# Input projection of a decoder layer: V tiles among the turns of x, and another order of the weight groups

## What was changed

V's weights become group 0, loaded after the first two x tiles and split in two halves beside tiles 1 and 2. V tile t is multiplied after the turns of x tile t + 2, in banks 6 and 7. The groups then run xc, cg, bg, qa, kb, qb. Gain, squares, bias rows and U move from V's space into the first five tiles of `mixT`. The two steps of bias rows stand before tiles 5 and 7, not 2 and 5. K rows are turned after the first and the second tile of the last group, six and five of them, in two banks where four were used; the row buffer keeps four places.

```diff
-GROUPS = ("qb", "kb", "qa", "xc", "cg", "bg")
+GROUPS = ("xc", "cg", "bg", "qa", "kb", "qb")
...
+        early = mixT[:, 0:8 - CH, :].rearrange("p c t -> p (c t)")
+        norm_g, scratch = early[:, 0:D], early[:, D:2 * D]
...
-        W_GROUPS = GROUPS + ("v",)
-
-        BIAS_AFTER = (2, 5)
+        W_GROUPS = ("v",) + GROUPS
...
+        BIAS_AFTER = (5, 7)
+        SPLIT_V = (1, 2)
+        V_LAG = 2
...
-        K_AFTER = [[0, 1], [2, 3], [4, 5], [6, 7], [8], [9], [10], [], []]
...
+        K_AFTER = [[9, 10, 0, 1, 2, 3], [4, 5, 6, 7, 8], []]
+        K_ORDER = [m for part in K_AFTER for m in part]
...
+            sp.dma_start(x_tile[1], io["x"][1]).then_inc(x_loaded[1], 16)
+            load_w(0)
+            sp.dma_start(x_tile[2], io["x"][2]).then_inc(x_loaded[2], 16)
...
+            sp.wait_ge(projected, CH * (len(GROUPS) - 1))
+            load_bias(sp, io, keep, range(EARLY_BIAS))
+            for at, n in enumerate(K_ORDER):
+                kind, t = K_JOBS[n]
+                sp.wait_ge(k_copied, at + 1)
...
+            def copy_v(t):
+                act.wait_ge(v_made, t + 1)
+                nc.scalar.activation(V[0:tokens(t), t, :], bank[6 + t % 2][0:tokens(t), :], ACT.Copy).then_inc(v_copied, 1)
+
+            def copy_k(part):
+                for n in K_AFTER[part]:
+                    at = K_ORDER.index(n)
+                    kind, tile = K_JOBS[n]
+                    act.wait_ge(k_turned, at + 1)
+                    if at >= KR:
+                        act.wait_ge(k_stored[at % KR], 16 * (at // KR))
+                    c, m = (BW if kind == "b" else P), tokens(tile)
+                    nc.scalar.activation(k_rows[0:m, at % KR, 0:c], bank[6 + at % 2][0:m, 0:c], ACT.Copy).then_inc(k_copied, 1)
...
+                if t in SPLIT_V:
+                    split_w(0, (SPLIT_V.index(t),))
+                if t > V_LAG:
+                    copy_v(t - 1 - V_LAG)
...
+            def v_tile(t):
+                if t >= 2:
+                    pe.wait_ge(v_copied, t - 1)
+                pe.wait_ge(xT_rest_made, 2 * t + 2)
+                cols = slice(P * t, P * t + tokens(t))
+                for k in range(KD):
+                    if t == 0 and k % (KD // 2) == 0:
+                        pe.wait_ge(w_rest_made, 2 * k // KD + 1)
+                    for x, (wt, xt) in enumerate(((w_hi, xT_hi), (w_rest, xT_hi), (w_hi, xT_rest))):
+                        ins = nc.tensor.matmul(bank[6 + t % 2][0:tokens(t), :], xt[:, k, cols], w_tiles(wt, 0)[:, k, :],
+                                               start=(k == 0 and x == 0), stop=(k == KD - 1 and x == 2))
+                ins.then_inc(v_made, 1)
...
+                if t >= V_LAG:
+                    v_tile(t - V_LAG)
+            for t in range(TT - V_LAG, TT):
+                v_tile(t)
+
+            def turn_k(n):
+
+                at = K_ORDER.index(n)
+                kind, t = K_JOBS[n]
+                if at >= 2:
+                    pe.wait_ge(k_copied, at - 1)
...
+                if g == GROUPS[-1]:
+                    if j == 0:
+                        pe.wait_ge(last_copied, 1)
+                        pe.wait_ge(act_out, total(act_pieces, n - 1))
+                        pe.wait_ge(dve_out, total(dve_pieces, n - 1))
+                    for m in K_AFTER[j]:
+                        turn_k(m)
```

More of the change, by code:

```diff
@@ L136, in project_in @@
         smallT = p.sb("smallT", [P, CH, 19])
-        V_flat = V[:, :, :].rearrange("p t c -> p (t c)")
-        norm_g, scratch = V_flat[:, 0:D], V_flat[:, D:2 * D]
-        bias_out = [V_flat[0:n, 2 * D + GW * k:2 * D + GW * k + GW] for k, n in enumerate((A_H, B_H))]
+        early = mixT[:, 0:8 - CH, :].rearrange("p c t -> p (c t)")
+        norm_g, scratch = early[:, 0:D], early[:, D:2 * D]
+        bias_out = [early[0:n, 2 * D + GW * k:2 * D + GW * k + GW] for k, n in enumerate((A_H, B_H))]
         UW = 2 + SEQ + NB * (NT + 2)
-        U = V_flat[:, 0:CH * UW].rearrange("p (c t) -> p c t", c=CH)
+        U = early[:, 0:CH * UW].rearrange("p (c t) -> p c t", c=CH)
         KT_flat = KT[:, :, :].rearrange("p k t -> p (k t)")
@@ L211, in project_in @@
         WAITS = {"qa": 5, "v": 2}
+        BIAS_3 = 64
         def w_part(buf, n, c):
@@ L231, in _ @@
         def _(sp):
[L232 to L239, removed]
             def load_w(n):
                 g, s = W_GROUPS[n], n % 2
-                if n >= 2:
-                    sp.wait_ge(projected, CH * (n - 1))
+                if n == 2:
+                    sp.wait_ge(v_made, TT)
+                if n > 2:
+                    sp.wait_ge(projected, CH * (n - 2))
                 if g == "v":
@@ L260, in load_w @@
                     sp.dma_start(dst, io["w_in"][:, :, c:c + BW]).then_inc(w_loaded[s], 16)
+            sp.dma_start(x_tile[0], io["x"][0]).then_inc(x_loaded[0], 16)
+            sp.dma_start(norm_g[:, :], io["norm_mix"].partition_broadcast(P)).then_inc(g_loaded, 16)
+            sp.dma_start(x_tile[1], io["x"][1]).then_inc(x_loaded[1], 16)
+            load_w(0)
+            sp.dma_start(x_tile[2], io["x"][2]).then_inc(x_loaded[2], 16)
             for t in range(3, TT):
@@ L265, in _, with store_v @@
                 sp.dma_start(x_tile[t % 3][0:tokens(t), :], io["x"][t]).then_inc(x_loaded[t % 3], 16)
-                if t == 5:
-                    load_w(0)
-            load_w(1)
[L270 to L290, removed]
+                if t == 3:
+                    sp.dma_start(onehot, io["bias_rows"]).then_inc(small_loaded, 16)
+                    sp.dma_start(table[0:NBUCK, :], io["table"]).then_inc(small_loaded, 16)
+                    sp.dma_start(small[0:16, :], io["state_conv"]).then_inc(small_loaded, 16)
+                    sp.dma_start(small[16:19, :], io["conv_w"]).then_inc(small_loaded, 16)
+            load_w(1)
+            def store_v(t):
                 sp.wait_ge(v_copied, t + 1)
@@ L298, in _ @@
                     sp.dma_start(io["b_v_prompt"][t], V[:, t, P:VW]).then_inc(v_stored, 16)
[L299 to L304, removed]
+            for t in range(TT - V_LAG):
+                store_v(t)
+            for k, heads in enumerate(((0, A_H), (A_H, HEADS))):
+                sp.wait_ge(bias_act, k + 1)
+                sp.wait_ge(bias_dve, k + 1)
+                sp.dma_start(io["bias_row"][heads[0]:heads[1], :], bias_out[k][:, :]).then_inc(bias_stored, 16)
+            for t in range(TT - V_LAG, TT):
+                if t == TT - 1:
+                    load_w(2)
+                store_v(t)
+            sp.wait_ge(bias_stored, 32)
+            sp.dma_start(io["bias_copies"], io["bias_row"].unsqueeze(1).to_broadcast([HEADS, P, GW])).then_inc(bias_copied, 16)
+            for n in range(3, len(W_GROUPS)):
+                load_w(n)
+            sp.wait_ge(last_copied, 1)
+            sp.dma_start(io["conv_prompt"], conv_rows[0:2, :]).then_inc(conv_stored, 16)
+            sp.dma_start(io["conv_sample"], conv_rows[2:18, :]).then_inc(conv_stored, 16)
+            sp.wait_ge(bias_copied, 16)
+            sp.wait_ge(projected, CH * (len(GROUPS) - 1))
[3 more added lines that the diff above has]
+                sp.wait_ge(k_copied, at + 1)
+                rows = k_rows[0:tokens(t), at % KR, 0:BW if kind == "b" else P]
+                to = (io["b_k_sample"] if t == QT_N else io["b_k_prompt"][t]) if kind == "b" else \
+                    (io["a_k_sample"] if t == QT_N else io["a_k_prompt"])
+                sp.dma_start(to, rows).then_inc(k_stored[at % KR], 16)
             sp.wait_ge(conv_stored, 32)
@@ L336, in x_hi, with split_w @@
                                          ACT.Copy).then_inc(xT_hi_made, 1)
-            def split_w(n):
+            def split_w(n, parts=range(2)):
                 act.wait_ge(w_loaded[n % 2], w_count(n))
-                for c in range(2):
+                for c in parts:
                     nc.scalar.activation(w_part(w_hi, n, c), w_part(w, n, c), ACT.Copy).then_inc(w_hi_made, 1)
+            def copy_v(t):
[10 more added lines that the diff above has]
+                    nc.scalar.activation(k_rows[0:m, at % KR, 0:c], bank[6 + at % 2][0:m, 0:c], ACT.Copy).then_inc(k_copied, 1)
             act.wait_ge(const_ready, 2)
@@ L357, in _ @@
                     nc.scalar.activation(bias_out[k][:, 0:512], bank[4][0:(A_H, B_H)[k], :], ACT.Copy).then_inc(bias_act, 1)
+                if t in SPLIT_V:
+                    split_w(0, (SPLIT_V.index(t),))
+                if t > V_LAG:
+                    copy_v(t - 1 - V_LAG)
             x_hi(TT - 1)
-            split_w(0)
+            split_w(1)
+            for t in range(TT - 1 - V_LAG, TT):
+                copy_v(t)
             for n in range(CH * len(GROUPS)):
@@ L363, in _ @@
                     act.wait_ge(xT_rest_made, 2 * TT)
+                if g == "qa" and j == 0:
+                    act.wait_ge(last_picked, 1)
                 for i in act_pieces[g]:
@@ L375, in _ @@
```

(78 more changed lines are left out.)

## The computation

```python
qa, ka, va, qb, kb, vb, xc, bg, cg = split_in(rmsnorm(x, norm_mix) @ w_in)   # 1024 -> 2816 columns
up = pad(cg * xc)                       # prompt: two zero rows ahead; sample: state_conv ahead
oc = bg * causal_conv(up, conv_w)       # three taps
...                                     # attention over qa, ka, va and qb, kb, vb, with a bias table
state = (ka[:, S - la:], va[:, S - la:], kb[:, S - lb:], vb[:, S - lb:], up[:, -(CONV_WIDTH - 1):])
y = x + concat(oa, ob, oc) @ w_out
y = y + hier_moe(rmsnorm(y, norm_ffn), ...)
y = rmsnorm(y, norm_final)
```

## The kernel as it stood

| what | value |
|---|---|
| time, median of 3 | 1193.54 us (1193.3 to 1194.38) |
| profiled execution | 1193.65 us, span 1191.9 us |
| busy, TensorE / VectorE / ScalarE | 89% / 49% / 40% |
| mean granted TensorE clock | 0.94 |
| clock 10 to 20 us, 20 to 30 us, 30 to 44 us | 1.00, 0.54, 0.50 |
| TensorE busy 10 to 20 us, 20 to 30 us, 30 to 44 us | 6.95, 8.67, 5.51 us |
| last TensorE wait in 40 to 305 us | 5.4 us, for `w_rest` (VectorE), before the first group |
| first V tile copied out of PSUM | 264.06 us |
| first matmul of attention | 314.45 us |
| K row store, issue to landing | 2.0 us (median of 8) |
| load of one 384-column group | 7.1 us (median of 6, 1536 KB) |

### Its profile

One profiled execution on the slowest core, in us unless ns is written; L12 is line 12 of the kernel. 1 busy time (PEld: TensorE's weight loads), 2 busy tenths in 40 slices (PEclk: granted clock), 3 DMA queues, 4 the chain that ended last, 5 costly groups with the idle time before them and its releaser, 6 DMA issues. The chain is left out here.

```text
span 1191.9 us, 16318 instructions
## 1 busy us (share of the span) xinstructions
PE 1062.5 (89%) x5923; PEld 864.3 (73%) x5924; DVE 588.1 (49%) x972; ACT 470.9 (40%) x736; POOL 136.7 (11%) x133
## 2 busy tenths in 40 slices
PE   5799999999899998878999549999999999999960
PEld 3699999998556666546888438888887788888740
DVE  5411113420166653325334566665599976659634
ACT  6311111101366652324223223554378645546424
POOL 0000000000100000000000011312234332124220
PEclk8699999999789999998999759999999999999985
DMA  6125111222450007966322563678699966789438
GB/s 222 64 55 204 49 53 53 71 65 79 122 132 1 2 1 203 289 187 206 133 107 90 196 235 95 217 270 282 214 381 394 377 221 221 268 284 395 130 71 317
DMA packets 104161, 207.34 MB, mean 174 GB/s; under 512 B 12648, under 2 KB 47249, under 8 KB 104075
## 3 DMA queue, kind: packets, MB, share of 16 engines
q1 hardware_dynamic: 96764, 179.89, 42.8%
q0 software_dynamic: 7344, 26.74, 8.6%
HBM read 175.75 MB, written 36.55 MB: 178 GB/s over the span
## 5 line engine op out<-in xcount | busy, mean ns | idle before, releaser
L545 PE MATMUL bank<-xT_hi,w_hi 128*128 128x384 f32 (+1 forms) x432 | 95.4, 329 | 5.4 <-DVE w_rest L408 5.4
L545 PE MATMUL bank<-xT_rest,w_hi 128*128 128x384 f32 (+1 forms) x432 | 94.4, 327 | 0.0
L545 PE MATMUL bank<-xT_hi,w_rest 128*128 128x384 f32 (+1 forms) x432 | 94.3, 326 | 0.0
L1748 DVE TENSOR_TENSOR down_rest<-w_down,down_hi 128x2048 fp32r<-128x2048 f32 x32 | 71.9, 2288 | 20.7 <-ACT down_hi L1743 19.9
L1867 POOL DMA_INDIRECT x_rows<-y_out,out_id x24 | 58.5, 2437 | 188.1 <-DVE rows L1922 171.1
L1975 PE MATMUL gate<-gate_hi,rowsT_hi 128*128 128x512 f32 x192 | 77.1, 402 | 0.7 <-ACT rowsT_hi L1881 0.7
L1976 PE MATMUL gate<-gate_rest,rowsT_hi 128*128 128x512 f32 x192 | 77.6, 404 | 0.0
L545 PEld LDWEIGHTS bank<-xT_hi,w_hi 128*128 128x128 f32 x432 | 73.4, 190 | 5.6 <-issue 5.6
L2010 PE MATMUL y<-down_hi,hidT_hi 128*128 128x512 f32 x192 | 77.0, 401 | 0.0
L1976 PE MATMUL up<-up_rest,rowsT_hi 128*128 128x512 f32 x192 | 75.7, 394 | 0.0
L1975 PE MATMUL up<-up_hi,rowsT_hi 128*128 128x512 f32 x192 | 75.2, 392 | 0.0
(11 more groups left out here) (278 smaller groups left out, 2060.4 us busy)
## 6 DMA issues: line engine op xcount, KB each, us to landing
w_gate<-in_w_gate SPq DMA_DIRECT2D x16, 2048.0 KB, 12.6
w_up<-in_w_up SPq DMA_DIRECT2D x16, 2048.0 KB, 12.8
w_down<-in_w_down SPq DMA_DIRECT2D x16, 2048.0 KB, 14.2
stage<-in_w_in SPq DMA_DIRECT2D x6, 1536.0 KB, 7.1
k_cache<-in_cache_b_k SPq DMA_DIRECT2D x8, 768.0 KB, 10.1
bias_scratch<-bias_one_row SPq DMA_DIRECT2D x1, 5800.0 KB
mixT<-in_x_prompt SPq DMA_DIRECT2D x8, 512.0 KB, 4.1
x<-in_x_prompt SPq DMA_DIRECT2D x8, 512.0 KB, 4.0
```

Of the source, the lines that this page charges most:

```text
L545: ins = nc.tensor.matmul(bank[3 * (n % 2) + i][:, 0:m], w_tiles(wt, n // CH)[:, k, cols], xt[:, k, c:c + m], start=(k == 0 and x == 0), st ...
L1748: self.nc.vector.tensor_tensor(self.rest[which][half][:, k, :], self.raw[which][half][:, k, :], self.hi[which][half][:, k, :].bitcast(F32) ...
```

## On the chip

Change in run time: -1.1%.

The changed kernel took 1179.49 us (median of 4, 1177.97 to 1182.83) beside 1193.96 us for the kernel before on the same chip: ratio 0.9885, with a 95% interval from 0.9865 to 0.9905, so 11 to 16 us less. The profiled execution took 1180.3 us with a span of 1178.5 us, 13.4 us under the span before.

The account below looks back on a forecast made before the run. The prediction held that TensorE bounds the input projection from 44 us on, so only filling the first 44 us pays: 12 us gained, 3 us given back for K rows, net 9, lowered to 8.5, giving 1185 us, range 1180.5 to 1190.

Parts of the forecast that it names:

- the main mechanism: First 44 us, before the first weight matmul: V started early fills TensorE there; gain 12 us before the K rows.
- The start of V: Head of the kernel: weights land near 15 us, x tile 2 near 17 us, V tile 0 starts by about 21 us.
- The 0.5 us held back for a later start: Start of V: allowance for a later V start, lowering the net gain from 9 us to 8.5.
- That TensorE would not stall between V tiles: V tiles: each turn and V tile, over 6 us, outlasts ScalarE's 3.4 us per tile, so TensorE should stay busy.
- The price of turns and bias steps: Between 21 and 44 us: six turns of 1.09 us, two bias steps of 2.11 us, with small turns about 11 us.
- The handover to attention: Behind the input projection: no term of its own; stages behind were taken as shifted, not changed.
- The slow start: First 16 us at clock 0.87: about 2 us, only moved to V's first tile.
- K rows: K turns in batches of six and five over two banks: 1.5 us of waiting each, 3 us given back.
- The wait for a store: K row batches: from the fifth tile on, each also waits for a store, within the 1.5 us per batch.
- The rival of a late, slow V: V tiles: late x tiles, half clock through most V tiles, costing over 20 us, about 1203 us; chance of slower 0.04.

## Looking back

### Why the prediction came out too small

The change was forecast to save 8.5 us, to 1185 us with a range from 1180.5 us. It saved 14.5 us, to 1179.49 us, just under the range, and 12.8 us when measured again (1180.89 us, just inside it). The direction and the main mechanism were right. One term of the sum, what the turns and bias steps cost among V tiles, was mis-sized most, and two smaller ones were taken as nothing.

**Main cause.** V's nine tiles are multiplied while x is still being normed and turned. The first weight matmul stands at 21.03 us and not at 44.15 us, and TensorE waits for nothing from there until the K rows at 270 us. With V left as the first group but put behind all the turns, attention started at 317.9 us and the kernel took 1199.54 us; with V among the turns it was 301.2 us and 1180.89 us. The filling is thus worth 16.7 us by the start of attention, more than the change as a whole (13.1 us), because the rest of the change by itself costs time: without the filling attention starts 3.5 us later than in the kernel before (314.45 us).

**The start of V: right, and partly by luck.** V was forecast at 21 us from the rate at which the queues moved the x tiles and 2 MB of weights, and came at 21.03 us. The transfers were quicker than forecast: the weights were there at 13.72 us and not near 15 us, and ScalarE squared x tile 2 at 15.54 us, before the 17 us at which it was to arrive. The way from there to V was longer, 5.5 us in place of 4 us: VectorE first split half of the weights (15.67 us, 2.29 us long), and the turn of tile 2 at 19.41 us ran at half pace (1.97 us against 1.03 us later). The 0.5 us held back for a later start was not needed. That TensorE would not stall between V tiles was right.

**The price of turns and bias steps: the step that failed.** Six turns taken at 1.09 us each and two bias steps at 2.11 us each made, with the small turns, about 11 us to be paid out of the 23 us. From start to start of V's matmuls the trace shows 0.79, 0.79, 2.66, 0.80, 2.66 and 0.92 us (the third and fifth with a bias step, the last with the small turns), 8.6 us in all. Durations had been added that overlap their neighbours: a turn of duration 1.03 us moved its successor by 0.79 us. The bias steps were a little shorter too, 1.88 us each. Miss: 2.4 us.

**The handover to attention: not in the sum.** Before, the last V tile was copied (0.59 us) and its two stores were issued (0.47 and 0.60 us) before attention began, and TensorE stood for 2.45 us. Now the last tile belongs to the queries, whose copies take 0.82 us and which no store follows: 1.16 us. Miss: 1.3 us. No run changes this end alone, but when the K rows were put behind the last tile the gap grew to 3.2 us, so what stands last does bear on it.

**The slow start: not only moved.** It was taken as 2 us in either kernel. Before, the projection began at half pace, and its first tile took 13.7 us (44.15 to 57.88 us) against 11.8 us for the second: 1.9 us, as forecast. After, the projection has no such start, and V's first tile, with the start of V at 21.03 us and the next turn at 27.43 us, takes 6.40 us against 5.68 us for the second (28.22 to 33.90 us), so only 0.7 us is left. Of the 1.2 us won, 0.6 us is lost again in V and projection tiles that run slightly longer than before; why is not shown. Miss: 0.6 us net.

V's first matmuls of 512 columns start 0.42 us apart (21.61 to 22.03 us), and 0.23 us apart from 22.79 us on. The trace's first record of the granted clock, full speed (2.4 GHz), begins at 22.67 us; the pace ahead of it is that of the lower level, 1.2 GHz. The Trainium skill, page "TensorE: Matmul & The Clock Gate", section "Wait — 56ns, not 53.3ns?", gives 426.7 ns from start to start for 512 columns at 1.2 GHz, and 215.7 ns at 2.4 GHz. The trace agrees with the first; its 0.23 us, where nearly every matmul has a load of its stationary side (35 loads for 36 matmuls from 23 to 30 us), is somewhat longer than the second figure of the Trainium skill.

**K rows: right in size, by luck.** 3 us were set aside, all of it for waiting. Before, they were not hidden behind V, as the prediction had it, since TensorE itself turns them: eleven K turns moved V's matmuls by 2.6 us (0.57 us for two tiles, from 270.35 to 270.92 us, being one case). After, the two batches hold the projection up for 3.05 and 2.86 us. The difference is 3.3 us, but only 1.9 us of it are waits, for ScalarE's copies; the other 1.4 us are turns that cost more in a row than singly between V tiles. The wait for a store, expected from the fifth tile on, came once, at the last tile, where ScalarE waited 0.42 us.

Sum from the traces: 23.1 - 8.6 - 3.3 + 0.6 + 1.3 = 13.1 us, the measured shift of attention. The forecast sum was 23 - 11 - 3 = 9 us, lowered to 8.5. The three misses, of the turns and bias steps, the slow start and the handover, all went the same way.

**The rival of a late, slow V** (1203 us) did not come: V's matmuls ran at half pace for 1.4 us only. What ended it so soon is not shown. The turn of x tile 2 had kept TensorE at work since 19.41 us, but with V tile t put behind the turn of tile t + 5 TensorE worked without a wait from 26.6 us on, and V's first matmuls at 33.63 us still ran at half pace for 1.4 us. With V behind all the turns, where every turn of the head ran at half pace, it lasted another 2.7 us from V's start at 46.15 us.

### What to carry to other kernels

If TensorE waits in a stage of preparation, look for a product that needs one prepared tile at a time and move it in there; here each V tile needed one x tile, while every other group needed all nine. Price what is put between matmuls from start to start of its neighbours, not by its own duration. Then look at what becomes last in the stage, since its copy and its stores stand ahead of the next one.

### What was not expected of the hardware

The same work can last nearly twice as long alone as among other matmuls. The same bias step (six matmul instructions) lasted 1.88 us between V tiles and 3.57 us where only turns and idle time stood around it; the eight transposes of a turn lasted 1.03 and 1.97 us. Turns around it do not always make it slow: in the kernel before, the first bias step took 2.11 us (at 14.38 us, with a turn of 1.09 us behind it) and the second 4.03 us.

The granted clock of a window did not always show this. With V put behind all the turns the windows (stretch, length, busy of TensorE, weight loads, VectorE, ScalarE and GpSimd, granted clock, DMA share, GB/s) read:

```profile
20.00:30.00 10.00, 6.56 (x26) 4.15 (x25) 9.62 (x13) 6.82 (x15) 0.00 (x0) 1.00 0.34 113
30.00:44.00 14.00, 11.34 (x33) 5.20 (x31) 8.74 (x16) 8.21 (x17) 0.00 (x0) 1.00 0.47 167
```

The clock reads 1.00, yet the turns and bias steps in this very stretch ran at half pace. The records of the clock in the traces settle which reading is right. In this variant the first record begins at 49.15 us, at full clock, and there the starts of V's matmuls come from 0.43 to 0.23 us apart. Ahead of it there is no record, and a window without one reads 1.00. In the changed kernel the first record begins at 22.67 us, in the kernel before at 13.97 us: the sixteen transposes just ahead of it took 3.60 us, which is half pace too, though the window of 10 to 20 us reads 1.00. From 20.80 to 48.10 us the kernel before has a record of half the clock (0.54 and 0.50 in the windows), and its turns last 1.97 us there. Ahead of the first record the durations tell the clock, and the window does not.
